# Query products of a tile gathered at the heads of two steps of stick-breaking attention, with other orders on VectorE and ScalarE there

## The diff under test

The 40 query products are made three at the head of steps 3, 7, 11, 15 and 19 and five at the head of steps 4, 8, 12, 16 and 20, where before two were made in each of steps 0 to 19. In those ten steps VectorE takes the softplus and rounding of both units ahead of the absolute values, and drains a query tile ahead of them in the steps 4, 8, 12, 16 and 20. VectorE takes the output of a head pair one step later, after the step's absolute values and softplus; the low parts of query chunk 2 are made in step 5 in place of step 1. ScalarE rounds the quarters of a weight chunk at the end of a step instead of ahead of the exponentials, in other steps, and VectorE's low parts of them move with these.

```diff
--- before.py
+++ after.py
@@ -126,9 +126,12 @@
     return max(0, -(-(products - LEAD) // SHARE))
 
 
-Q_SLOTS = 5 * KD // 2
+Q_STEPS = {}
+for _t in range(5):
+    Q_STEPS[4 * _t + 3], Q_STEPS[4 * _t + 4] = 3, KD - 3
+Q_MOVED = {4 * _t + 4: _t + 3 for _t in range(5)}
 PIECES = 4
-SB_HIGHS = {4: 0, 6: 1, 8: 2, 10: 3, 13: 4, 15: 5, 17: 6, 19: 7, 21: 8, 23: 9, 25: 10, 27: 11}
+SB_HIGHS = {5: 0, 8: 1, 9: 2, 12: 3, 13: 4, 16: 5, 17: 6, 20: 7, 21: 8, 24: 9, 25: 10, 28: 11}
 SB_LOWS = {i + 1: n for i, n in SB_HIGHS.items()}
 
 
@@ -877,13 +880,13 @@
             if i < slots:
                 sb_decay(2 * i)
                 sb_decay(2 * i + 1)
-            if i in SB_HIGHS:
-                sb_high(SB_HIGHS[i])
             for e in range(2):
                 if i >= 2:
                     sb_weights(2 * (i - 2) + e)
                 if i < slots:
                     sb_logs(2 * i + e)
+            if i in SB_HIGHS:
+                sb_high(SB_HIGHS[i])
         layer("o", squares_of_two("up3"), second_rounded=True)
         feed_forward(3, "final")
         norm_root("final")
@@ -1390,36 +1393,43 @@
                 dve.wait_ge(sb_arg, cleared)
             nc.vector.tensor_copy(soft_hi[:, soft_span(u)], tmp[:, u % 6, 0:n]).then_inc(sb_rounded, 1)
 
+        def sb_output(pair):
+
+            src = ps[:, VALUE_BANK[pair], :]
+            dve.wait_ge(sb_values, 8 * (pair + 1))
+            dve.wait_ge(staged, 2 * (pair + 1))
+            then(nc.vector.tensor_copy(o_hi[:, pair, :], src))
+            by_token = "p (t n) -> p t n"
+            then(nc.vector.tensor_tensor(o_lo[:, :, P * pair:P * (pair + 1)], src.rearrange(by_token, t=ST),
+                                         o_hi[:, pair, :].bitcast(f32).rearrange(by_token, t=ST),
+                                         ALU.subtract))
+            nc.vector.memset(scratch, 0.0).then_inc(y_split, 1)
+
         slots = SB_HEADS * ST // 2
         for i in range(slots + 3):
+            beside = i in Q_STEPS
             if 1 <= i <= slots:
                 sb_softplus(2 * (i - 1))
                 sb_rounds(2 * (i - 1))
+                if beside:
+                    sb_softplus(2 * (i - 1) + 1)
+                    sb_rounds(2 * (i - 1) + 1)
+            if i in Q_MOVED:
+                sb_query(Q_MOVED[i])
             if i < slots:
                 sb_absolute(2 * i)
                 sb_absolute(2 * i + 1)
-            if i % 4 == 3 and i < Q_SLOTS:
-                sb_query(3 + i // 4)
-            if 1 <= i <= slots:
+            if 1 <= i <= slots and not beside:
                 sb_softplus(2 * (i - 1) + 1)
                 sb_rounds(2 * (i - 1) + 1)
-            if i == 1:
+            if i >= 7 and i % 4 == 3:
+                sb_output((i - 7) // 4)
+            if i == 5:
                 dve.wait_ge(lo_ready, first["q"] + 2)
                 low("q", 2)
             if i in SB_LOWS:
                 sb_low(SB_LOWS[i])
-            if i >= 6 and i % 4 == 2:
-
-                pair = (i - 6) // 4
-                src = ps[:, VALUE_BANK[pair], :]
-                dve.wait_ge(sb_values, 8 * (pair + 1))
-                dve.wait_ge(staged, 2 * (pair + 1))
-                then(nc.vector.tensor_copy(o_hi[:, pair, :], src))
-                by_token = "p (t n) -> p t n"
-                then(nc.vector.tensor_tensor(o_lo[:, :, P * pair:P * (pair + 1)], src.rearrange(by_token, t=ST),
-                                             o_hi[:, pair, :].bitcast(f32).rearrange(by_token, t=ST),
-                                             ALU.subtract))
-                nc.vector.memset(scratch, 0.0).then_inc(y_split, 1)
+        sb_output(SB_PAIRS - 1)
         update_two("o", "up3", split_gain="ffn2_norm1")
         feed_forward(3, "up3", "final", None, None)
         invert_root("final")
@@ -1821,9 +1831,11 @@
                              skip_group_check=True).then_inc(sb_values, 1)
 
         slots = SB_HEADS * ST // 2
+        taken = KD
         for i in range(slots + 3):
-            if i < Q_SLOTS:
-                query_products(KD + 2 * i, KD + 2 * i + 2)
+            if i in Q_STEPS:
+                query_products(taken, taken + Q_STEPS[i])
+                taken += Q_STEPS[i]
             if i < slots:
                 sb_scores(i)
             if 2 <= i < slots + 2:
```

## The program it belongs to

```python
def stick_breaking_attention(q, k, v):
    ...
    for blk in range(s_len // Q_BLOCK):
        ...
        z = jnp.einsum('bhqd,bhkd->bhqk', qb, kb, preferred_element_type=jnp.float32) * scale
        ...
        log_beta = jax.nn.log_sigmoid(z)
        log_one_minus = jnp.where(causal, jax.nn.log_sigmoid(-z), 0.0)
        log_remain = lax.cumsum(log_one_minus, axis=3, reverse=True) - log_one_minus
        weights = jnp.where(causal, jnp.exp(log_beta + log_remain), 0.0)
        outs.append(jnp.einsum('bhqk,bhkd->bhqd', weights.astype(vb.dtype), vb))
    return jnp.concatenate(outs, axis=2)
...
            q = split_heads(u @ attn_w_q[i])
            o = stick_breaking_attention(q, k_shared, v_shared)
            o = o.transpose(0, 2, 1, 3).reshape(b, s, d)
            h = h + o @ attn_w_o[i]
```

## Where the time went without the edit

| | |
|---|---|
| median of 3 runs | 2619.55 us (2618.54 to 2620.21) |
| the profiled execution | 2613.31 us, span 2611.6 us |
| PE busy | 2520.8 us (97% of the span) |
| PEld busy | 1990.6 us (76%) |
| DVE busy | 1070.0 us (41%) |
| ACT busy | 710.5 us (27%) |
| POOL busy | 996.1 us (38%) |
| chain that ended last | PE 89%, DVE 6%, issue 3%, ACT 2% |

### One profiled run, no edit

One profiled execution on the slowest core, in us unless ns is written; L12 is line 12 of the kernel. 1 busy time (PEld: TensorE's weight loads), 2 busy tenths in 40 slices (PEclk: granted clock), 3 DMA queues, 4 the chain that ended last, 5 costly groups with the idle time before them and its releaser, 6 DMA issues.

```text
span 2611.6 us, 30315 instructions
## 1 busy us (share of the span) xinstructions
PE 2520.8 (97%) x11686; PEld 1990.6 (76%) x11686; DVE 1070.0 (41%) x1592; ACT 710.5 (27%) x921; POOL 996.1 (38%) x323
## 2 busy tenths in 40 slices
PE   7998999989999999989999999999999989999998
PEld 5866787668788888658888888888888666888886
DVE  5473724648422314965223210422311666522301
ACT  2333123333222122242222222222222453222221
POOL 3421243213344443014444443444444553444442
PEclk9999999999999999999999999999999999999999
DMA  3321132112222222512222233322224100222222
GB/s 139 112 81 65 53 108 105 59 47 81 97 96 96 78 93 104 140 58 92 96 96 86 89 104 129 129 96 96 81 99 152 54 17 33 97 96 96 81 100 76
DMA packets 42034, 235.84 MB, mean 90 GB/s; under 512 B 5344, under 2 KB 5344, under 8 KB 21472
## 3 DMA queue, kind: packets, MB, share of 16 engines
q1 hardware_dynamic: 41808, 232.60, 26.0%
q10 hardware_dynamic: 144, 2.10, 0.2%
HBM read 222.86 MB, written 6.29 MB: 88 GB/s over the span
## 4 chain that ended last, share of the span: by engine, by line
PE 89%; DVE 6%; issue 3%; ACT 2%; POOL 0%; SPq 0%; DMA 0%; DVEq 0%; ACTq 0%; POOLq 0%
PE ps L1436 27%; PE ps L1438 26%; PE ps L1437 26%; PE ps L1806 1%; PE ps L1712 1%; PE ps L1674 1%; PE ps L1645 1%; PE ps L1681 1%; PE ps L1450 1%; PE ps L1624 1%; PE ps L1792 1%; PE ps L1633 1%; PE ps L1819 1%; DVE small L1119 1%; DVE score L1113 0%
## 5 line engine op out<-in xcount | busy, mean ns | idle before, releaser
L503 POOL TENSOR_TENSOR w_lo<-raw,w_hi 128x2048 fp32r<-128x2048 f32 (+1 forms) x208 | 883.2, 4246 | 1423.3 <-ACT w_hi L615 1423.3
L1436 PE MATMUL ps<-x_hi,w_hi 128*128 128x512 f32 x2048 | 811.2, 396 | 25.3 <-DVE x_lo L905 18.0
L1438 PE MATMUL ps<-x_hi,w_lo 128*128 128x512 f32 x2048 | 800.0, 391 | 0.0
L1437 PE MATMUL ps<-x_lo,w_hi 128*128 128x512 f32 x2048 | 798.9, 390 | 0.0
L1436 PEld LDWEIGHTS ps<-x_hi,w_hi 128*128 128x128 f32 x2048 | 385.8, 188 | 124.6 <-issue 37.9
L615 ACT ACTIVATE w_hi<-raw 128x2048 fp32r<-128x2048 f32 (+1 forms) x217 | 379.7, 1750 | 336.8 <-PE ps L1438 329.0
L1438 PEld LDWEIGHTS ps<-x_hi,w_lo 128*128 128x128 f32 x2048 | 385.4, 188 | 81.4
L1437 PEld LDWEIGHTS ps<-x_lo,w_hi 128*128 128x128 f32 x2048 | 386.2, 189 | 77.0
L1015 DVE TENSOR_TENSOR tmp<-ps,rms_b 128x512 f32<-128x512 f32 x88 | 60.9, 692 | 589.1 <-PE ps L1438 578.6
L1436 PE MATMUL ps<-hid_hi,w_hi 128*128 128x512 f32 x704 | 278.1, 395 | 0.0
L1438 PE MATMUL ps<-hid_hi,w_lo 128*128 128x512 f32 x704 | 278.1, 395 | 0.0
(11 more groups left out here) (202 smaller groups left out, 2469.7 us busy)
## 6 DMA issues: line engine op xcount, KB each, us to landing
raw<-in_w_up SPq DMA_DIRECT2D x88, 1024.0 KB, 4.9
raw<-in_w_down SPq DMA_DIRECT2D x64, 704.0 KB, 4.1
raw<-in_w_feat SPq DMA_DIRECT2D x24, 1024.0 KB, 4.9
raw<-in_w_pw SPq DMA_DIRECT2D x12, 1024.0 KB, 5.0
raw<-in_w_tok SPq DMA_DIRECT2D x8, 1024.0 KB, 4.9
raw<-in_w_out SPq DMA_DIRECT2D x8, 1024.0 KB, 4.9
shifted<-conv_in SPq DMA_DIRECT2D x80, 67.5 KB, 2.1
bias<-in_bias_t SPq DMA_DIRECT2D x8, 512.0 KB, 6.1
```

The costliest lines, as they stand in the source:

```text
L503: nc.gpsimd.tensor_tensor(w_lo[:, s, 0:w], raw[:, s, 0:w], w_hi[:, s, 0:w].bitcast(f32), ALU.subtract).then_inc(lo_ready, 1)
L1436: nc.tensor.matmul(out, hi, src_hi, start=start, stop=False, skip_group_check=True)
L1437: nc.tensor.matmul(out, hi, src_lo, start=False, stop=False, skip_group_check=True)
L1438: return nc.tensor.matmul(out, lo, src_hi, start=False, stop=stop, skip_group_check=True)
```

## Forecast, written ahead of the run

The prediction took TensorE as nearly full over steps 0 to 19 and the VectorE and ScalarE chain as the later bound. Removing 8.4 us and adding 9.2 us gave +0.8 us, 2620.5 us, range 2614 to 2627 us.

## Measured

Run time stayed within half a per cent, down by 0.27%.

The kernel after takes 2611.86 us (median of 7 runs, 2609.59 to 2613.80), where the kernel before took 2619.55 us: a ratio of 0.9973, with a 95% interval from 0.9964 to 0.9983. That is 7.7 us less.

The account below looks back on a forecast made before the run.

Parts of the forecast that it names:

- The waits for the drain and the low parts: TensorE, steps 0 to 19: waits of 1.9 us for a query tile's drain and 2.0 us for its weights' low parts go.
- Fewer blocks of products: Steps 0 to 19: ten blocks of query products instead of twenty save switches, about 2 us as an estimate.
- The opening: Steps 0 to 2: no products between the scores, so first scores reach VectorE earlier; 2.5 us saved, products being partly cover.
- The late output: Steps 7, 11, 15 and 19: TensorE waits about 1.9 us each for a head pair's output, 7.7 us added in all.
- Five products at the head of step 20: Head of step 20: five query products take 4.0 us and cover an idle 2.47 us, so 1.5 us are added.
- The stretch up to step 20 as a whole: Attention up to step 20: 8.4 us removed and 9.2 us added, a sum of +0.8 us.
- The later steps: Steps behind 20: bound by the chain through VectorE and ScalarE, not by TensorE, so they keep their length.
- the case that the wait for the output is hidden: Alternative outcome: TensorE's wait for a head pair's output is hidden, giving 2613 us; no chance of its own given.

## Afterwards

### Why the prediction was wrong, and where it was right

The attention is told here in three stretches: the opening (from the last matmul of the down projection to the scores of step 4), the rounds (to the scores of step 20) and the later steps (to the first output product). Half clock is 1.2 GHz.

**The main cause.** The kernel is faster because of where the query products stand: three and five at the heads of two steps in four, from step 3 to step 20. With this alone it took 2608.3 us, 10.7 us below the kernel before (ratio 0.9963, 0.9949 to 0.9977). In its trace the rounds took 74.24 in place of 80.24 us: waits of 3.3 us were gone, an idle 2.47 us at step 20 was filled, and fewer blocks saved 1.9 us. With the new orders on VectorE and ScalarE alone the kernel took 2627.6 us, 8.6 us above. The full change, at 2611.9 us, gives some of the gain back.

**The waits for the drain and the low parts: right.** The prediction had them go, 3.9 us. In the trace after, both are gone from TensorE's waits. One was partly a cover for another: with the 2.0 us wait for low parts taken away alone, 0.83 us of waiting for the drain appeared at the same place, the stretch up to step 20 became 1.2 us shorter, and the time did not move (ratio 0.9999, 0.9990 to 1.0008).

**Fewer blocks of products: right in size.** The prediction gave 2 us. With the products alone gathered, the four rounds are shorter by 1.9 us beside the waits and the idle time that went. This is a difference that the gathering leaves, whatever in it makes it up.

**The opening: right in sign and about in size.** The prediction gave 2.5 us. The first arguments came 4.0 us earlier (22.63 us behind the down projection, before 26.64). Up to the scores of step 4 the kernel after took 33.20 and 31.76 us in two traces, and before 35.45 us; two products fewer stand in it (1.6 us), so that 0.7 us are gained in the trace with 3.4 us of half clock there and 2.1 us in the one with none. It takes the new orders too: with the products moved alone the opening took 37.47 us, 6.8 us of it at half clock.

**The late output: right in mechanism and size.** The prediction put the wait at 1.9 us in each of four steps. The trace shows 1.84 us, four times. But the wait is not what the late output costs in all. Taking it away, by taking the output ahead of the absolute values, brought only 2.3 us (2609.6 in place of 2611.9 us, with overlapping intervals) where 7.4 had stood: waits for the exponentials rose from 6.0 to 10.7 us, since every later link of the chain through ScalarE moved back with the absolute values.

**Five products at the head of step 20: the first step that failed, a term of the sum.** The prediction charged them with 4.0 us, took off the idle 2.47 us that they cover, and added 1.5 us. Between the scores of step 19 and of step 20 that is about so: 5.14 us before, and 8.13 us after, of which 1.84 us are the wait for the output, so 1.2 us more. But those products were taken out of the steps ahead, and the prediction credited nothing for that. Steps 17 to 20 made six products before and make eight now. Two more cost 1.6 us and cover 2.47 us, so the term is -0.9 and not +1.5 us. The round of steps 16 to 20 with the products alone moved shows it: 18.54 us, before 19.86 us. With this term put right, the prediction's own sum up to step 20 is -1.6 us and not +0.8 us.

**The stretch up to step 20 as a whole: near by luck.** The traces show 115.69 us before (117.10 in one of four, with a stretch of half clock) and 116.59 and 115.68 us in two executions after, +0.9 and 0.0 us, beside a forecast of +0.8. But the stretches of after held 6.8 and 3.4 us at half clock, which cost up to 3.4 and 1.7 us, and that of before none. The term that was wrong and the clock that was left out went against each other. (A sum of +0.8 us is also 2620.4 us, where the prediction says 2620.5.)

**The later steps: the second step that failed.** The prediction said that the steps behind 20 keep their length, as they are bound by the chain through VectorE and ScalarE. They are bound by that chain, and the change shortened just this chain: a weight rounding of 0.61 us no longer stands ahead of the exponentials and an output no longer stands ahead of the absolute values. The waits at the heads of steps 24 and 28 fell from 3.14 to 1.75 us, and the stretch from 61.9 to 59.8 us, 2.1 us less, in both traces of after. The runs tell the two orders apart: with the rounding moved and the output left ahead the wait was 2.69 us, with the new orders and no gathering 1.75 us, and with the products moved alone 3.14 us.

**The granted clock: the third step that failed, a term that was left out.** The prediction took the waits of one trace of before, and its sum had no term for TensorE's clock. That execution took 2613.3 us while the runs had a median of 2619.6 us. Two executions of the kernel before, at equal waits, differed by 4.4 us in the attention: in one the clock was at 1.2 GHz behind the 2.0 us wait and throughout 2145 to 2155 us, in the other it was at 2.4 GHz behind that wait and for some two thirds of the second stretch. Over all runs the span times the missing share of the clock was 31.1 us before and 27.2 us after, 3.9 us less, where the means fell by 6.4 us. These 3.9 us are an upper bound of the clock's part, as half clock under an idle TensorE costs nothing. Runs of one recorded clock still differ by 2.6 to 5.5 us. That agrees with the terms put right: -1.6 us up to step 20 and -2.1 us behind it are -3.7 us, or 2615.9 us; the 4 us from there to 2611.9 us are of the clock's size.

The Trainium skill ("TensorE: Matmul & The Clock Gate", "What's actually happening") states that TensorE's clock has only two levels, and that how a kernel meets the change between them differs from run to run, as the hardware's watch on activity does not start with the kernel. If that holds here, one trace is one draw. The four traces of the kernel before agree: later steps of 61.9, 61.9, 64.9 and 61.9 us with the same waits.

**What came near for another reason.** The prediction named 2613 us for the case that the wait for the output is hidden. The time came near that, but the wait was not hidden: 7.4 us of it stand in the trace.

**What stays open.** That the kernel after loses less to half clock rests on the clock of whole timed runs, in which code lies that the change leaves alone. The traces do not show it: the attention held 20.5 and 17.1 us at half clock after, and 13.7, 13.7, 13.7 and 23.9 us before. All four traces of before are of runs below its median. Where a usual run of before spends its time, and why the clock of the timed runs is higher after, is therefore not shown. Taking the one wait of 2.0 us away alone did not raise the clock (32.6 us lost beside 31.1). That the full change is slower than its products alone (3.5 us) or than itself with the output first (2.3 us) is likely, and lies within the intervals' overlap.

### What to carry to other kernels

Work with no deadline of its own, such as products for a later tile, is worth most where the engine waits for a chain anyway: place it by the waits in the timeline. In this kernel a few large blocks did better than many small ones. When work is moved, take it off where it leaves as well as adding it where it lands: here a sum that did only the latter was off by 2.4 us. Before writing "these steps keep their length", look at what stands ahead of the chain's links on every engine that it passes: an order changed for one stretch acts in all. And compare the profiled execution's own time with the timed runs first; if it lies below all of them, the sum needs a term that this trace does not show.

### What the runs showed of the hardware

Two executions of one program with the same waits to 0.1 us took 61.9 and 64.9 us for the same 12 steps, by the length of the stretches at 1.2 GHz. Over their whole attention 10.2 us more at 1.2 GHz went with 4.4 us more of time. Half clock followed a wait of only 1.99 us in one execution of the kernel before and not in three others. In both traces of the kernel after it followed the first of four waits of 1.84 us and none of the three others. Over 17 runs the kernel before spread by 7.5 us (2613.26 to 2620.78 us) on one core, as much as the change is worth.
